# Decode attention values with two heads per matmul over 256 value columns

### What does this kernel compute?

```python
def page_step(carry, xs):                      # one page of 128 keys
    s = jnp.einsum('bqhjd,bkhjd->bhjqk', qf, kp) * scale + bias
    ...
    p = jnp.exp(s - m_new[..., None])
    acc = acc * alpha[..., None] + jnp.einsum('bhjqk,bkhe->bhjqe', p, v)
...
o = acc / l[..., None]
d = o[..., 0, :] - lam * o[..., 1, :]          # the two halves combined, per head
d = d * lax.rsqrt(jnp.mean(d * d, axis=-1, keepdims=True) + EPS) * subln_g
```

### What does the change do?

The score copies keep only the 16 live columns of each head, so a page has 64 columns instead of 128. One matmul takes the 32 columns of two heads over the 256 value columns of the same two heads; the results of a head against the other head's values are also computed, and not used. Even pages add into rows 0 to 63 of bank 6, odd pages into rows 64 to 127, and `o`, with a selection matrix for the new row order, adds both. The softmax factors stand in the old row order, so a new step `turn_d` permutes them with a one-column matmul (PSUM bank 7) after `turn_vs`, and VectorE copies the column and then builds `dsel`. The final copy of bank 6 has 256 columns instead of 128. The constants grow by a 128 by 128 permutation, and `modbc` loses an unshared quarter.

```diff
--- before.py
+++ after.py
@@ -61,7 +61,7 @@
 NPAR = PC_WDT + KT * SH
 
 K_ID, K_ONE, K_NM, K_KS2, K_KBC, K_COMB, K_JAB, K_DAB, K_DSEL = 0, 128, 256, 328, 330, 402, 466, 468, 470
-K_HOT8, K_IOTA, K_N = 502, 518, 519
+K_HOT8, K_IOTA, K_PERM, K_N = 502, 518, 519, 647
 
 R_SUB, R_SSD, R_SKIP = 0, VD, VD + SH * SP_
 R_N = R_SKIP + SH
@@ -80,7 +80,7 @@
     ("v", 0), ("new", 0), ("vb", 0), ("att", 0), ("pvt", 0), ("v", 1), ("val", 0), ("pvt", 1), ("att", 1), ("vb", 1), ("turn_v", 0), ("att", 2),
     ("val", 1), ("v", 2), ("pvt", 2), ("vb", 2), ("turn_v", 1), ("val", 2), ("att_t", 0), ("v", 3), ("att", 3), ("att_t", 1), ("pvt", 3), ("vb", 3),
     ("turn_v", 2), ("val", 3), ("tok", 0), ("turn_v", 3), ("ada", 16), ("tok", 1), ("tok", 2), ("ada", 17), ("pvt", 4), ("tok", 3), ("tok", 4),
-    ("val", 4), ("turn_vs", 0), ("att_v", 0), ("seg", 0), ("pvt", 5), ("state", 0), ("val", 5), ("y", 0), ("pvt", 6), ("gmod", 0), ("att_t", 2),
+    ("val", 4), ("turn_vs", 0), ("turn_d", 0), ("att_v", 0), ("seg", 0), ("pvt", 5), ("state", 0), ("val", 5), ("y", 0), ("pvt", 6), ("gmod", 0), ("att_t", 2),
     ("pvt", 8), ("ada", 18), ("att_t", 3), ("val", 6), ("pvt", 7), ("att_v", 1), ("att_v", 2), ("ada", 19), ("mix", 1), ("val", 8), ("val", 7),
     ("att_v", 3), ("o", 0), ("out_s", 0), ("gmod", 1), ("out_s", 1), ("mix", 0),
 ]
@@ -105,7 +105,7 @@
     ("conv", 4), ("half", 18), ("K", 2), ("conv", 5), ("K", 3), ("turn_c", 0), ("K", 4), ("near", 0), ("cfm", 0), ("half", 19), ("half", 20),
     ("K", 5), ("K", 6), ("K", 7), ("new", 0), ("half", 21), ("att", 0), ("att", 1), ("half", 22), ("att_w", 0), ("half", 23), ("low", 1),
     ("turn_v", 0), ("z", 0), ("att", 2), ("turn_v", 1), ("att_w", 1), ("att_w", 2), ("att", 3), ("turn_v", 2), ("dsel", 0), ("tok", 0), ("turn_v", 3),
-    ("tok", 1), ("tok", 2), ("tok", 3), ("tok", 4), ("turn_vs", 0), ("seg", 0), ("att_w", 3), ("decay", 0), ("state", 0), ("gate", 0), ("ssd", 0),
+    ("tok", 1), ("tok", 2), ("tok", 3), ("tok", 4), ("turn_vs", 0), ("turn_d", 0), ("seg", 0), ("att_w", 3), ("decay", 0), ("state", 0), ("gate", 0), ("ssd", 0),
     ("low", 2), ("mix_low", 1), ("o", 0), ("low", 3), ("norm", 0), ("mix", 0), ("gain", 0), ("mix_low", 0), ("low", 4),
 ]
 
@@ -263,7 +263,7 @@
         scale_part = at(5440, TP)
         xown = at(7200, D)
         att_p = at(A_XP + 2080, 2, TP)
-        pT = at(A_XP + 3104, 2, IP * P)
+        pT = at(A_XP + 3104, 2, IP * 64)
         mix = at(A_XA, D)
         mh, ml = at_r(A_XA + D, KT, OWN), at_r(A_XA + D + KT * OWN, KT, OWN)
 
@@ -275,7 +275,7 @@
         pages, pages_r = twin("pages", [P, 2, IP * TP])
         vtk_f, vtk_r = twin("vtk", [P, SLOT])
         vtk = vtk_f[:, :].rearrange("p (t w) -> p t w", t=4)
-        modbc = sb("modbc", [OWN, 4, D])
+        modbc = sb("modbc", [OWN, 3, D])
         part = sb("part", [P, TP])
         vmask = sb("vmask", [P, TP])
         near = sb("near", [P, H, NEAR])
@@ -300,7 +300,7 @@
         endb = sb("endb", [P, 2 * SH])
         ptc = part[:, :].rearrange("p (k t q) -> p k t q", k=2, t=4)
         rcomb = sb("rcomb", [P, 2, OWNP])
-        dsel, o_sb = sb("dsel", [P, H * DT]), sb("o_sb", [P, VD])
+        dsel, o_sb = sb("dsel", [P, H * DT]), sb("o_sb", [P, 2 * VD])
         small = sb("small", [P, 64])
         idx, ptab, idxf = sb("idx", [P, PAGES], I32), sb("ptab", [P, PAGES], I32), sb("idxf", [P, PAGES])
 
@@ -658,11 +658,11 @@
                 for q in range(IP if g < GROUPS else 1):
                     if g < GROUPS and q % 2 == 0:
                         pe.wait_ge(S(f"values_loaded{g % 2}{q // 2}"), 32 * (g // 2 + 1))
-                    for h in range(H):
-                        m = P if g < GROUPS else DT
-                        v_ = pages[:, g % 2, q * TP + h * VD:q * TP + (h + 1) * VD] if g < GROUPS else vs[:, h * VD:(h + 1) * VD]
-                        p_ = pT[:, g % 2, q * P + 32 * h:q * P + 32 * h + 32] if g < GROUPS else o_sb[0:DT, 32 * h:32 * h + 32]
-                        ins = mm(bk[6][32 * h:32 * h + 32, 0:VD], p_, v_, start=(g == 0 and q == 0), stop=(g == GROUPS - 1 and q == IP - 1))
+                    for k in range(2):
+                        r, cols = 64 * (q % 2) + 32 * k, slice(2 * k * VD, 2 * (k + 1) * VD)
+                        v_ = pages[:, g % 2, q * TP + cols.start:q * TP + cols.stop] if g < GROUPS else vs[:, cols]
+                        p_ = pT[:, g % 2, q * 64 + 32 * k:q * 64 + 32 * k + 32] if g < GROUPS else o_sb[0:DT, 32 * k:32 * k + 32]
+                        ins = mm(bk[6][r:r + 32, 0:2 * VD], p_, v_, start=(g == 0 and q < 2), stop=(g == GROUPS - 1 and q >= 2))
                     if g < GROUPS and q % 2 == 1:
                         ins.then_inc(S("values_used"), 1)
                 if g == GROUPS:
@@ -768,6 +768,10 @@
                     for t in range(4):
                         ins = tr(b[:, t * P:(t + 1) * P], vT[:, n, t * P:(t + 1) * P], ident)
                     ins.then_inc(S("turn_ps"), 1)
+                elif kind == "turn_d":
+                    pe.wait_ge(S("o_sb"), 1)
+                    b = turn_bank(item)
+                    mm(b[:, 0:1], cst[:, K_PERM:K_PERM + P], small[:, M_DR:M_DR + 1], start=True, stop=True).then_inc(S("turn_ps"), 1)
                 elif kind == "turn_vs":
                     b = turn_bank(item)
                     for h in range(H):
@@ -888,8 +892,10 @@
                 elif kind == "o":
 
                     pe.wait_ge(S("o_sb"), 2)
+                    turned(pe, ("turn_d", 0))
                     for h in range(H):
-                        ins = mm(bk[3][OWNP:OWN, h * VD:(h + 1) * VD], dsel[:, h * DT:(h + 1) * DT], o_sb[:, :], start=True, stop=True)
+                        ins = mm(bk[3][OWNP:OWN, h * VD:(h + 1) * VD], dsel[:, h * DT:(h + 1) * DT],
+                                 o_sb[:, h % 2 * VD:(h % 2 + 1) * VD], start=True, stop=True)
                     ins.then_inc(S("att_done"), 1)
                 elif kind == "mix":
 
@@ -1096,10 +1102,9 @@
                         act.wait_ge(S("c_done"), 1)
                     if 2 <= n < GROUPS:
                         act.wait_ge(S("values_used"), 2 * (n - 1))
-                    if n < GROUPS:
-                        A(pT[:, n % 2, :], bk[7][:, :], ACT.Copy).then_inc(S("turn_sb"), 1)
-                    else:
-                        A(o_sb[0:DT, :], bk[7][0:DT, 0:P], ACT.Copy).then_inc(S("turn_sb"), 1)
+                    out, rows_ = (pT[:, n % 2, :], bk[7][:, :]) if n < GROUPS else (o_sb[0:DT, 0:64], bk[7][0:DT, 0:P])
+                    A(out.rearrange("p (g c) -> p g c", c=16), rows_.rearrange("p (g c) -> p g c", c=32)[:, :, 0:16], ACT.Copy)\
+                        .then_inc(S("turn_sb"), 1)
                 elif kind == "att":
                     act.wait_ge(S("att_m"), n + 1)
                     A(att_p[:, n % 2, :], att_p[:, n % 2, :], ACT.Exp, bias=small[:, M_AM + n:M_AM + n + 1],
@@ -1183,7 +1188,7 @@
                 if item in (("up", 6), ("up", 8)):
                     n = k // 2 - 3
                     act.wait_ge(S("mod_ps"), 11 + n)
-                    A(modbc[:, 3, n * TP:(n + 1) * TP], bk[6 + n][0:OWN, :], ACT.Copy).then_inc(S("mod_sb"), 1)
+                    A(modbc[:, 0, n * TP:(n + 1) * TP], bk[6 + n][0:OWN, :], ACT.Copy).then_inc(S("mod_sb"), 1)
                 if kind == "up" and k % 2 == 1:
                     g = k // 2
                     used(act, FIRST[item])
@@ -1523,12 +1528,16 @@
                     v.wait_ge(S("exp_done"), 5)
                     L(v.tensor_reduce(small[:, M_DS:M_DS + 1], small[:, M_DL:M_DL + 5], AX, ALU.add))
                     L(v.reciprocal(small[:, M_DR:M_DR + 1], small[:, M_DS:M_DS + 1]))
-                    L(v.tensor_tensor(small[:, M_DR:M_DR + 1], small[:, M_DR:M_DR + 1], small[:, M_DC:M_DC + 1], ALU.mult))
-                    v.tensor_scalar(dsel[:, :], cst[:, K_DSEL:K_DSEL + H * DT], small[:, M_DR:M_DR + 1], None, ALU.mult).then_inc(S("o_sb"), 1)
+                    v.tensor_tensor(small[:, M_DR:M_DR + 1], small[:, M_DR:M_DR + 1], small[:, M_DC:M_DC + 1], ALU.mult)\
+                        .then_inc(S("o_sb"), 1)
+                elif kind == "turn_d":
+                    L(v.tensor_copy(small[:, M_DR + 1:M_DR + 2], bk[7][:, 0:1]))
+                    v.tensor_scalar(dsel[:, :], cst[:, K_DSEL:K_DSEL + H * DT], small[:, M_DR + 1:M_DR + 2], None, ALU.mult)\
+                        .then_inc(S("turn_sb"), 1)
                 elif kind == "o":
                     v.wait_ge(S("new_used"), 1)
                     v.wait_ge(S("values_used"), 2 * GROUPS)
-                    v.tensor_copy(o_sb[:, :], bk[6][:, 0:VD]).then_inc(S("o_sb"), 1)
+                    v.tensor_copy(o_sb[:, :], bk[6][:, 0:2 * VD]).then_inc(S("o_sb"), 1)
                 elif kind == "norm":
 
                     v.wait_ge(S("att_squares"), 1)
@@ -1593,7 +1602,7 @@
                     used(v, FIRST["down", 4 * c + 7])
                     v.wait_ge(S("mod_sb"), 8)
                     cols = down_cols(c)
```

(7 more changed lines are left out.)

### What did one profiled run look like?

The page is one execution under the profiler, slowest core; times in us unless marked ns, Lnnn a source line. Parts: engine busy times, 40 slices in busy tenths (PEclk is TensorE's granted clock), DMA queues, the critical chain, the costliest instruction groups (busy, mean ns, idle before and its releaser), DMA issues.

```text
span 357.4 us, 6849 instructions; the slowest of 8 cores (346.1 to 357.4 us)
## 1 busy us (share of the span) xinstructions
PE 318.9 (89%) x2478; PEld 228.5 (64%) x2478; DVE 221.7 (62%) x340; ACT 180.1 (50%) x254; POOL 79.1 (22%) x86
## 2 busy tenths in 40 slices
PE   2777687989999999987989899999999999999992
PEld 0633376748678598866778565665455566667892
DVE  2133683687788587012535452568799778787882
ACT  1512442455375655126526240645687887866741
POOL 1000088001364463540653444000010000000000
PEclk9985599999999999998999989999999999999998
DMA  7999999999998997672565999786999999999911
GB/s 175 312 318 359 323 302 337 268 332 333 316 326 281 306 325 280 210 174 108 143 214 164 286 309 259 281 300 211 313 316 341 333 339 339 344 336 350 381 44 33
DMA packets 18580, 98.45 MB, mean 275 GB/s; under 512 B 3735, under 2 KB 3996, under 8 KB 9076
## 3 DMA queue, kind: packets, MB, share of 16 engines
q1 hardware_dynamic: 12708, 79.98, 68.2%
q0 software_dynamic: 5840, 18.04, 16.8%
HBM read 96.87 MB, written 1.14 MB: 274 GB/s over the span
## 4 chain that ended last, share of the span: by engine, by line
PE 57%; DMA 14%; DVE 8%; issue 7%; ACT 5%; another core or an unknown queue 4%; SPq 1%; POOL 1%; DVEq 0%; ACTq 0%; POOLq 0%
PE bank L643 21%; DMA ring<-in_weights 11%; PE bank L625 9%; PE bank L624 9%; PE bank L569 4%; DMA pages<-in_pages_k,idx 3%; DVE ring_r L409 3%; PE bank L785 2%; ACT arena L966 2%; PE bank L665 2%; PE bank L603 1%; ACT high_r L396 1%; DVE arena_r L409 1%; PE bank L740 1%
## 5 line engine op out<-in xcount | busy, mean ns | idle before, releaser
L624 PE MATMUL bank<-arena_r,high_r 128*128 128x260 f32 x224 | 61.6, 296 | 2.0 <-DVE ring_r L377 1.6
L625 PE MATMUL bank<-arena_r,high_r 128*128 128x260 f32 x224 | 59.2, 286 | 1.4 <-issue 1.4
L538 POOL DMA_INDIRECT pages<-in_pages_k,idx x32 | 37.0, 1156 | 90.6 <-PE bank L785 49.8
L643 PE MATMUL bank<-ring_r,arena_r 128*72 128x512 f32 (+2 forms) x148 | 51.9, 351 | 0.0
L643 PE MATMUL bank<-high_r,arena_r 128*72 128x512 f32 (+2 forms) x184 | 50.1, 360 | 0.1
L624 PEld LDWEIGHTS bank<-arena_r,high_r 128*128 128x128 f32 x224 | 43.0, 192 | 9.3 <-issue 9.3
L966 ACT ACTIVATE arena<-bank 128x512 f32<-128x512 f32 (+7 forms) x55 | 24.2, 481 | 44.1 <-remote 13.8
L625 PEld LDWEIGHTS bank<-arena_r,high_r 128*128 128x128 f32 x224 | 42.9, 192 | 1.0 <-issue 1.0
L538 POOL DMA_INDIRECT pages<-in_pages_v,idx x32 | 32.6, 1019 | 45.3 <-PE bank L665 34.2
L966 ACT ACTIVATE arena<-arena 128x523 f32<-128x523 f32 (+6 forms) x41 | 23.5, 590 | 31.1 <-DVE arena L1553 11.3
L643 PE MATMUL bank<-pages_r,arena_r 128*72 128x512 f32 (+1 forms) x136 | 36.3, 355 | 1.0 <-DVE arena_r L409 0.5
(11 more groups left out here) (263 smaller groups left out, 552.2 us busy)
## 6 DMA issues: line engine op xcount, KB each, us to landing
ring<-in_weights SPq DMA_DIRECT2D x56, 1024.0 KB
arena<-in_weights SPq DMA_DIRECT2D x13, 1024.0 KB, 16.4
vtk<-in_weights SPq DMA_DIRECT2D x3, 1024.0 KB
arena<-in_x_feat SPq DMA_DIRECT2D x2, 1040.0 KB, 8.8
arena<-in_gains SPq DMA_DIRECT2D x2, 288.0 KB
pages<-in_pages_k,idx POOLq DMA_INDIRECT x32
pages<-in_pages_v,idx POOLq DMA_INDIRECT x32
near<-bias_table POOLq DMA_DIRECT2D x2, 192.0 KB, 14.1
```

The source lines that it names most:

```text
L538: pool.indirect_dma_start(pages[:, g % 2, q * TP:(q + 1) * TP], None, src, bass.IndirectOffsetOnAxis(idx[:, page:page + 1], 0)).then_inc(l ...
L624: mm(b0[0:m, 0:HF], w_[:, f, c0:c0 + m], x[:, f, 0:HF], start=st, stop=en)
L625: ins = mm(b1[0:m, 0:HF], w_[:, f, c0:c0 + m], x[:, f, HF:T], start=st, stop=en)
L643: ins = mm(out, x_[:, f, m0:m0 + m], w_[:, j, :], start=start and j == 0 and k == 0, stop=stop and j == len(fs) - 1 and k == 2)
```

### How fast was the old version?

| what | value |
|---|---|
| median of 3 runs | 361.63 us (354.85 to 372.56) |
| the profiled execution | 358.92 us |
| span of its slowest core | 357.4 us (cores: 346.1 to 357.4 us) |
| PE busy | 318.9 us, 89% of the span |
| PE weight loads busy | 228.5 us, 64% |
| DVE busy | 221.7 us, 62% |
| ACT busy | 180.1 us, 50% |
| POOL busy | 79.1 us, 22% |
| moved by DMA | 98.45 MB, mean 275 GB/s |
| chain that ended last | PE 57%, DMA 14%, DVE 8%, issue 7%, ACT 5% |

### What happened to the run time?

The edit cost 1.1% of the run time.

The changed kernel takes 361.06 us (median of 4 runs, 359.83 to 362.00), the kernel before 358.93 us in the runs set beside it (4 runs, 354.85 to 372.56, among them the three of the table before). The ratio is 1.0108, interval 1.0062 to 1.0154: slower by 1.1%, about 3.9 us. That is more than the two medians differ by, since some executions are slower as a whole, many of them with the cores of one die at a lower mean clock, and every ratio here is formed without them. The forecast was no change (-0.2 us).

The account below looks back on a forecast made before the run. TensorE, nearly without a gap where the change acts, was taken as the bound. Terms -1.0 + 0.2 - 0.5 + 1.1 = -0.2 us gave a predicted 361.0 us, range 356.0 to 366.0.

Parts of the forecast that it names:

- The stall: Behind the turn of the new values TensorE waits for VectorE's copy: 0.85 us standing, about 0.3 us matmul, 1.1 us.
- The gain in the values steps: Values steps, half the matmuls with the same streamed work: about 1.0 us less over all eight groups.
- The step for the new keys: New keys' step has only two bands to run in: about 0.3 us now, 0.2 us more expected.
- ScalarE's copies of the turned scores: Eight ScalarE copies each fall from 0.60 us to about 0.38 us, 1.8 us in all.
- TensorE's wait behind one of them: TensorE waits for a ScalarE copy only at times, as 1.51 us before one turn; perhaps 0.5 us of gain counts.
- The wide last copy: The wider final copy hides behind the prompt's last values step; no term in the sum.
- the weight stream and the splitting of weights: Behind this stage, they would swallow part of a gain or loss; no size given.
- The feared path to a slower end: Stall delays state steps and page release, returning as page-load waits: 369 us; slower by over 2%, chance 0.06.

### Why the forecast of no change was wrong

**The main cause.** The kernel is 1.1% slower because the new one-column turn of the softmax factors stands directly behind the turn of the new values. Both use the one PSUM bank for turns, so TensorE, which takes its work in a fixed order, stands still for 1.52 us, on all eight cores of the profile after, until VectorE has copied the bank out. With that step moved behind the state matmuls of the Mamba-2 branch and nothing else changed, the kernel took 0.9964 of the time before (0.9915 to 1.0012), and the changed kernel on the same chip 1.0111 (1.0029 to 1.0193). On another chip the moved step gave 1.0006 (0.994 to 1.0073). With the standing still lengthened by five more round trips between the two engines the kernel took 1.0228.

**The stall was on the list and priced too low.** The forecast put 1.1 us on it: 0.85 us of standing and 0.3 us of matmul. It was 1.52 us of standing and 0.35 us of matmul, and the stretch up to the segment matmuls, the next step of the Mamba-2 branch, grew from 2.0 to at least 3.9 us on every core. The 0.85 us came from the one core of the profile before on which VectorE had just caught up, since TensorE had run there at half clock just before: the copy began 0.10 us after the turn's end. On another core (core 0) it began 0.69 us after it, behind VectorE's work on the token tiles, and so it does after the change. The step that failed is that a wait was read on one core, in a disturbed stretch; the term was 0.8 us too small.

**The gain in the values steps was not there.** This is the second step that failed, and by 0.9 us the larger one. The forecast took 1.0 us from the difference between 9.5 us for these steps and 8.5 us for score matmuls with as many streamed columns. Its reasoning, that the streamed work stays the same and only the instructions halve, was right; the difference was no cost of instructions. One of the eight steps had run at half clock (1.94 us instead of 1.08). At full clock a step of sixteen matmuls over 128 columns took 1.08 us, and one of eight matmuls over 256 columns 1.07 us. So about 0.1 us in all was to be had. With that in its place the forecast's own sum would have been +0.7 us, and with the stall at its true size as well +1.5 us, against about 3.9 us measured (2.2 to 5.5).

**The clock was left out.** Behind the gap the granted clock fell from 1.00 to about 0.5, from 2.4 to 1.2 GHz, on six of eight cores in the changed kernel's profile, before the state matmuls were through; on core 4 they took 7.88 us instead of 4.28. The stretch from the segment to the state matmuls went from 5.3 to 7.1 us in the mean of the cores, and 0.4 us more was lost just before it. The Trainium skill, "TensorE: Matmul & The Clock Gate", section "Part 1: The HAM clock gate", says that a hardware monitor sets this clock by how busy the engine has lately been. The traces bear that out in direction: with five round trips more, all eight cores fell at this place; with the turn moved, none of sixteen (two profiles) fell between segments and states, and the three that fell one step later did so behind a wait of 1.9 to 2.2 us for pages. In the kernel before, one core fell there behind such a wait of 1.83 us. But a gap of this size does not bring the fall surely. In a second profile of the changed kernel two of six cores fell, with the wait alone in the kernel before two of eight. With the gap filled by matmuls two of eight fell as well, each right behind a later standstill, of 1.34 and 1.49 us. The delay itself is in every trace; whether the clock falls behind it differs from core to core and from one execution to the next.

**What held, and what did not.** The step for the new keys went from 0.42 to 0.62 us, as forecast. ScalarE's copies of the turned scores went from 0.57 or 0.60 us to 0.36 to 0.39 us. TensorE's wait behind one of them went from 1.51 and 1.43 us on two cores to 1.11 to 1.29 us on three, 0.2 to 0.4 us of the 0.5 that was counted. The wide last copy (0.42 us against 0.29) stayed behind the prompt's last values matmuls. That the weight stream and the splitting of weights would swallow part of any loss did not show: from the step that combines the decode values to the end the cores took 123.2 us in the mean before and 122.9 us after, and with five round trips added 122.6 us, while single cores of the kernel before differ by 3 us. What did take part of the loss back stood nearer, in waits for value pages: TensorE stood 1.3 us for them in the mean of the cores before, 0.3 us after, none with five round trips more, and 1.2 and 1.8 us with the turn moved. The feared path to a slower end, in which the stall comes back as waits for page loads, went the other way. The time of 361.06 us falls on the forecast 361.0 us by luck: that figure was set from 361.63 us for the kernel before, against which -0.2 us would have been 361.4, and the kernel before read 358.93 us in the runs compared.

**The account.** In the first pair of profiles, in the mean of the cores: stall and new turn 1.9 us, as on the cores at full clock; 0.4 us more before the segment matmuls and 1.8 us between them and the state matmuls, nearly all of it the clock; 1.0 us back in waits for pages; and 0.4 us back in the rest, of which half is the half clock that one core had before, and the other half may be the shorter copies, without a run that shows it. That makes 2.7 us. Of the measured 3.9 us, with its interval from 2.2 to 5.5 us, 1.9 us are the part that every core pays at that place in every profile. How much of the rest is clock, and how much is which core happens to be last, is not settled: the cores of one execution differ by up to 12 us in when they reach this stage. Between the changed kernel and the one with the turn moved the mean of the cores differs by 2.7 us (353.2 and 350.6 us), the slowest core's time by about 5 us. With the same wait, and nothing else, put into the kernel before, it took 1.0037 of its time (0.9994 to 1.0079). That fits the 1.6 us by which the stretch grew there, but does not exclude no effect at all, and the mean of the cores grew by only 0.5 us (354.2 to 354.7). That the wide matmuls, the constants and the copies are not the main cause is shown by the kernel with the turn moved, which has them all.

### What carries over to other kernels?

A small step that shares a PSUM bank with the step just before it costs the whole wait for the other engine's copy, and with it the work that this engine still has ahead of the copy; put it where the bank has long been read, here behind the state matmuls. Before a difference between two groups of matmuls is booked as a gain, compare single steps at the same granted clock, since one step at half rate can make all of it. Read a wait on several cores, not only on the slowest. And when a delay is added ahead of waits for loads, count what it takes off them: here 1.0 us in the mean of the cores.

### What did the runs show of the hardware?

Halving the number of f32 matmuls with 32 columns of weights while doubling their streamed columns changed nothing in the time of a step (1.08 and 1.07 us for the same 2048 columns streamed into four bands of 32 rows). Weight loads and instruction count were no limit there.

A gap of about 1.5 us was followed by half clock on six of eight cores in one profile of a kernel, on two of six in the next of the same kernel, and on two of eight where it stood alone; a chain of short round trips, each with a matmul of 0.35 us at full clock, was followed by it on all eight. In the kernels without that gap, waits for value pages of 1.8 to 2.2 us right behind the state matmuls were followed by half clock on four cores, and one of 2.53 us was not. A round trip of a one-column matmul, VectorE's copy and the next matmul took 0.76 us at full clock and 0.97 us at half.

On six cores of three kernels with the delay TensorE stood a further 0.8 to 1.5 us ahead of the state matmuls, for VectorE's copy of the segment results, with VectorE idle and the matmuls over by the trace. The 24 cores without the delay (the kernel before and two profiles with the turn moved) show no such pause: their stretch from the segment to the state matmuls is 5.2 or 5.3 us. Its cause is open.
